# Two early expert weight pieces move ahead of the gathers; norm rows and mLSTM states move behind the last expert weights

### Which function is being tuned?

```python
for l in range(DEPTH):
    ...
    x = _layernorm(DN_ALPHA * x + mod[2] * mixer(h), ln_g[l, 0], ln_b[l, 0])
    h = x * (1.0 + mod[4]) + mod[3]
    x = _layernorm(DN_ALPHA * x + mod[5] * _hier_moe(h, ...), ln_g[l, 1], ln_b[l, 1])

def _hier_moe(h, ...):
    # comb (token, expert): the weights of the two chosen experts of the chosen group, else 0
    a = jnp.einsum("nd,edf->nef", hf, w_gate)
    u = jnp.einsum("nd,edf->nef", hf, w_up)
    hid = jax.nn.silu(a) * u * comb[..., None]
    return jnp.einsum("nef,efd->nd", hid, w_down)
```

### Which lines change?

SyncE requests the piece for `zT` as soon as the turned features are written, and the piece for `st0` as soon as that tile is free, both without waiting for the gathers; the piece for `hT` still waits for the last gather, whose source is written from it. GpSimd brings the gate rows where it did, but the norm rows of the second norm of a layer only when the last two down pieces have landed. The mLSTM states are requested behind the last two down pieces, and VectorE no longer waits for the norm rows ahead of pair 0.

```diff
+                def into_states():
+                    sp.wait_ge(S["heads_done"], l + 1)
+                    if l == 0:
+                        sp.wait_ge(S["pj_ready"], PJ_ROUTE + 1)
+                    sp.wait_ge(landed[0][1], 16 * (g0 // G + 1))
+                    sp.dma_start(early_up[2], A["w_moe"][(l * NE + G) * 3 + 1]).then_inc(landed[0][1], 16)
+                def into_features(u):
+                    sp.wait_ge(landed[u][0], 16 * (g0 // G + 1))
+                    sp.dma_start(early_up[u], A["w_moe"][(l * NE + G + u) * 3]).then_inc(landed[u][0], 16)
+                if l == 1:
+                    into_states()
                 sp.wait_ge(S["x_new"], NT * (2 * l + 1))
                 for half in (S["ht_a"], S["ht_d"]):
                     sp.wait_ge(half, NT * (2 * l + 1))
+                into_features(0)
+                if l == 0:
+                    into_states()
                 sp.wait_ge(rows_at[SC - 1], 16 * (l + 1))
-                for u in range(G):
-                    sp.wait_ge(landed[u][0], 16 * (g0 // G + 1))
-                    sp.dma_start(early_up[u], A["w_moe"][(l * NE + G + u) * 3]).then_inc(landed[u][0], 16)
-                sp.wait_ge(S["heads_done"], l + 1)
-                sp.wait_ge(landed[0][1], 16 * (g0 // G + 1))
-                sp.dma_start(early_up[2], A["w_moe"][(l * NE + G) * 3 + 1]).then_inc(landed[0][1], 16)
+                into_features(1)
...
                 bring(2, 1, 1)
-                if l == 0:
-                    sp.dma_start(st0[:, :, :], A["st_ml"]).then_inc(S["state_in"], 16)
                 with sp.Fori(3, NE // G) as i:
...
+                if l == 0:
+                    sp.dma_start(st0[:, :, :], A["st_ml"]).then_inc(S["state_in"], 16)
                 sp.wait_ge(used[2], g0 + NE)
...
-            def bring_rows(x):
+            def bring_gates(x):
                 pool.wait_ge(S["gate_st"], 32 * (x + 1))
                 pool.dma_start(gate_row[:, :, :], gate_store[x:x + 1].broadcast_to([P, 2, D])).then_inc(S["rows_in"], 16)
+            def bring_affine(x):
+                if x % 2:
+                    for u in range(G):
+                        pool.wait_ge(last_down[u], 16 * (x // 2 + 1))
                 pool.dma_start(ln_row[:, :, :], A["lnrows"][x:x + 1].broadcast_to([P, 2, D])).then_inc(S["rows_in"], 16)
...
                 if l == 0:
-                    bring_rows(1)
+                    bring_gates(1)
                     store_gate(1, 1)
...
                     pool.memset(keep[:, CH:N:P], 1.0).then_inc(S["ml_consts"], 1)
+                    bring_affine(1)
                     pool.wait_ge(S["acc_done"], 1)
...
-                    bring_rows(3)
+                    bring_gates(3)
+                    bring_affine(3)
...
-                dve.wait_ge(S["rows_in"], 32 * (2 * l + 2))
+                dve.wait_ge(S["rows_in"], 32 * (2 * l + 1) + 16)
                 keep_hidden(0)
```

More of the change, by code:

```diff
@@ L432, in backbone_step @@
         PJ_FRONT = [1, 1]
-        N_PJ_L0 = PJ_FRONT[0] + H * (PJ_HEAD + MV) - MV + 2 * NT + 2 * SC + 4
+        PJ_ROUTE = PJ_FRONT[0] + H * (PJ_HEAD + MV) - MV
+        N_PJ_L0 = PJ_ROUTE + 2 * NT + 2 * SC + 4
         PJ_END, PJ_QK = [], []
@@ L719, in _ @@
                 pool.wait_ge(S["heads_done"], l + 1)
-                bring_rows(2 * l)
+                bring_gates(2 * l)
+                bring_affine(2 * l)
                 affine(2 * l)
```

### What did one profiled run look like?

The page is one execution under the profiler, slowest core; times in us unless marked ns, Lnnn a source line. Parts: engine busy times, 40 slices in busy tenths (PEclk is TensorE's granted clock), DMA queues, the critical chain, the costliest instruction groups (busy, mean ns, idle before and its releaser), DMA issues.

```text
span 1141.2 us, 13425 instructions
## 1 busy us (share of the span) xinstructions
PE 1047.4 (92%) x4516; PEld 501.1 (44%) x4516; DVE 515.7 (45%) x1188; ACT 317.7 (28%) x546; POOL 97.3 (9%) x169
## 2 busy tenths in 40 slices
PE   6999999999988999999969999999978999999995
PEld 3444534444543333333435656645553433333442
DVE  2374232336553554555674123212765345555455
ACT  1343321222431222222233334341252122221223
POOL 4000000013230000000031000000430000000000
PEclk9999999999899999999989999999969999999998
DMA  9994447493598999999852313213468899999973
GB/s 368 421 398 184 194 194 271 172 412 145 235 359 337 416 419 421 422 422 420 347 223 117 128 58 138 74 37 119 167 256 369 312 420 422 418 418 422 422 306 115
DMA packets 51305, 328.08 MB, mean 287 GB/s; under 512 B 6144, under 2 KB 8784, under 8 KB 14528
## 3 DMA queue, kind: packets, MB, share of 16 engines
q1 hardware_dynamic: 44672, 299.92, 65.3%
q0 software_dynamic: 4832, 20.68, 4.8%
q10 hardware_dynamic: 1760, 6.94, 1.6%
HBM read 320.64 MB, written 6.88 MB: 287 GB/s over the span
## 4 chain that ended last, share of the span: by engine, by line
PE 60%; DMA 28%; DVE 5%; issue 3%; ACT 2%; SPq 2%; POOL 0%; DVEq 0%; ACTq 0%; POOLq 0%
PE bank L768 34%; DMA ring<-in_w_moe 22%; PE bank L1229 13%; DMA ring<-in_w_mod 4%; PE bank L794 3%; PE bank L1246 2%; PE bank L1253 2%; DMA ring<-in_w_out 1%; SPq L514 1%; PE bank L1288 1%; DVE zT L1919 1%; DMA region<-h_store,toki 1%; PE bank L1206 1%; DVE lstat L1922 1%; PE bank L1297 1%
## 5 line engine op out<-in xcount | busy, mean ns | idle before, releaser
L1229 PE MATMUL bank<-ring,region 128*64 128x512 f32 x976 | 225.3, 595 | 25.9 <-DMA ring<-in_w_moe 23.2
L768 PE MATMUL bank<-ring,hT 128*128 128x512 f32 x336 | 148.1, 596 | 0.0
L1229 PEld LDWEIGHTS bank<-ring,region 128*64 128x64 f32 x976 | 73.3, 137 | 147.5 <-issue 146.4
L1246 PE MATMUL bank<-ring,region 128*64 128x512 f32 x512 | 116.5, 598 | 0.9 <-ACT region L1779 0.9
L768 PEld LDWEIGHTS bank<-ring,hT 128*128 128x128 f32 x336 | 63.0, 190 | 77.8 <-issue 76.7
L768 PE MATMUL bank<-ring,region 128*128 128x512 f32 x192 | 85.4, 597 | 4.9 <-ACT region L1737 1.6
L1789 ACT ACTIVATE hi<-region 128x512 fp32r<-128x512 f32 x60 | 37.7, 630 | 169.8 <-DVE region L2375 169.8
L768 PE MATMUL bank<-hT,ring 128*128 128x384 f32 x224 | 77.5, 499 | 1.2 <-DMA ring<-in_w_in 1.2
L2370 DVE TENSOR_TENSOR region<-region,bank 128x256 f32<-128x256 f32 x32 | 13.5, 421 | 139.9 <-ACT region L1775 139.9
L1253 PE MATMUL bank<-hi,onehot 128*128 128x512 f32 x180 | 73.9, 410 | 0.0
L1253 PE MATMUL bank<-lo,onehot 128*128 128x512 f32 x180 | 70.6, 392 | 0.0
(11 more groups left out here) (355 smaller groups left out, 1288.9 us busy)
## 6 DMA issues: line engine op xcount, KB each, us to landing
ring<-in_w_moe SPq DMA_DIRECT2D x195, 1024.0 KB, 8.6
ring<-in_w_mod SPq DMA_DIRECT2D x42, 1024.0 KB, 11.1
ring<-in_w_in SPq DMA_DIRECT2D x21, 1024.0 KB, 8.1
region<-in_w_mod SPq DMA_DIRECT2D x5, 1024.0 KB, 13.8
ring<-in_w_out SPq DMA_DIRECT2D x4, 1024.0 KB, 7.3
ring<-in_w_out SPq DMA_DIRECT2D x8, 512.0 KB, 7.5
region<-gate_store POOLq DMA_DIRECT2D x4, 1024.0 KB, 7.7
region<-in_lnrows POOLq DMA_DIRECT2D x4, 1024.0 KB, 10.6
```

The costliest lines, as they stand in the source:

```text
L768: ins = pe.matmul(out, lhsT, rhs, start=start, stop=stop, skip_group_check=True)
L1229: ins = pe.matmul(bank[6][u * CAP:(u + 1) * CAP, :], xs[:, k, u * CAP:(u + 1) * CAP], places[u][:, at:at + 2 * DE], start=k == 0, stop=k = ...
L1246: ins = pe.matmul(bank[6 + y][u * CAP:(u + 1) * CAP, :], turned[:, f, u * CAP:(u + 1) * CAP], w, start=f == 0, stop=f == FE - 1, skip_grou ...
```

### How fast was the old version?

| what | before |
|---|---|
| time, median of 3 (lowest to highest) | 1143.75 us (1140.93 to 1145.75) |
| profiled execution: time, span | 1142.95 us, 1141.2 us |
| TensorE busy | 1047.4 us (92%) |
| moved by DMA | 328.08 MB, mean 287 GB/s |
| chain that ended last: TensorE, DMA | 60%, 28% |
| chain: DMA of expert weights into `ring` | 22.0% |
| DMA rate in 385 to 550 us (pairs of layer 0) | 421 GB/s |
| DMA rate in 915 to 1080 us (pairs of layer 1) | 420 GB/s |
| DMA share 300 to 310 us, 310 to 316 us (ahead of the gathers, layer 0) | 0.39, 0.26 |
| first gather issued, layer 0 and layer 1 | 312.68 us, 841.92 us |
| mLSTM states requested | 355.1 us |

### What was expected?

It took each layer's experts from pair 4 on to be bound by the weight stream. With 0 us from the stream, perhaps 1 us from the gathers and nothing added at layer ends, it predicted 1143 us, 8 times in 10 between 1136 and 1149.

### Faster or slower?

The changed kernel takes 1149.21 us (median of 20 runs, 1143.17 to 1153.87); the kernel before takes 1143.05 us (20 runs, 1138.78 to 1147.56). The medians lie 6.2 us apart. The profiled execution of the changed kernel took 1146.44 us (span 1144.7 us), 3.5 us more than the profiled one of before.

A forecast was written before the change was run, and what follows sets the result against it.

The forecast's parts named there:

- the stream of weights gains nothing: Ahead of each layer's weight-bound stretch: 4 and 3 MB moved out, 10 and 7.5 us by bytes, would gain 0 us.
- The test that the prediction drew from the two layers: Pair 2 to first long wait: 22.24 us with the states' 1 MB, 22.29 us without, so moved bytes don't count.
- the gathers gain perhaps 1 us with less beside them: At the gathers of token rows: fewer transfers beside them would save perhaps 1 us.
- the strongest way to slower: Both layers: early pieces delay token-row stores and gathers, up to 5 us each, giving about 1153 us; slower had 0.12.
- at the ends of the layers the norm rows land in a gap: At each layer's end: the moved norm rows land in a gap of the stream, so nothing is added.

### Why was the prediction wrong?

The main cause of the measured outcome: the two weight pieces that are requested ahead of the gathers delay the stores of the token rows that the gathers read. A 512 KB store took 8.0 us to land where it took 2.6 us, and the first gather started 2.60 us later behind its list of tokens in layer 0 and 1.70 us in layer 1. That is 4.3 us on the path in one execution; from the list to the first expert product it is 4.90 us. Over many runs the kernel became slower by 5.1 us (3.3 to 6.9 us), a part of which may go with a lower granted clock, as told in the last section. With the early pieces as the only change the kernel took 4.6 us more than before and lost 4.62 us between list and first product; with the early pieces put back and the rest of the change kept, the gap between list and gather was that of before in both layers and 0.07 us were lost.

Point by point:

- **That the stream of weights gains nothing: right.** The prediction said that DMA already runs dry ahead of the stretch that is bound by weights, since all places are full there. From the start of the third pair of experts to the last gate and up products layer 0 took 197.50 us before and 197.54 us after, and the DMA share fell to 0.13 and 0.12 just ahead of it. 4 MB taken out of a stretch that ends idle moved no work. Layer 1 took 198.07 us before, 199.37 us after and 197.99 us in a second execution of the changed kernel. The test that the prediction drew from the two layers, an equal way from there to the first long wait (22.24 and 22.29 us), was weaker than it looked: in layer 1 that way was 8.72 us in one execution of the changed kernel and 22.41 us in the other.
- **That the gathers gain perhaps 1 us with less beside them: wrong, and this is the step that failed.** In the sum this term stood at 1 us sooner; it measured 4.3 us later from list to gather and 4.90 us later from list to first product. The prediction counted what runs beside the gathers, and in its sum nothing for the stores ahead of them. Before the change the DMA share there was low (0.39 in 300 to 310 us, 0.26 in 310 to 316 us), but a share over 6 or 10 us does not tell whether the pieces meet the stores. In layer 0 one early piece, the one that lands in the tile `st0`, waits for the same event of TensorE, the first turned block of token rows, that sets off the stores; it was requested 1.1 us ahead of the first store in each of the three profiled executions that have the pieces ahead of the stores. In layer 1 the other one, for the tile `zT`, waits for the features out of which the rows are turned, and came 1.7 us ahead of the first store in two of them and 3.7 us in the third. So in all of them a 1 MB piece fell onto the stores, whenever these came. The prediction named this as the strongest way to slower, priced it at 5 us in each layer, and gave slower by over 0.5% a chance of 0.12. Its size came out at about 2 us a layer, because the list for the gather comes 4.3 to 5.7 us after the last store is requested in all six executions profiled, and only a landing later than that is lost. In layer 0 there was little to spare: before the change the last store landed 0.34 us ahead of the list.
- **That at the ends of the layers the norm rows land in a gap and add nothing: nearly, but not quite.** GpSimd issues the rows only after the last down pieces have landed, and 1.5 us later the pieces of the extra experts, which are worked behind the pairs, are requested. The ends took 0.9 us more in sum with the whole change, and about 1 us more with the moved rows and states as the only change; with that alone the kernel took 2.5 us more (0.2 to 4.8 us). What makes up the rest of that stays open.
- **The range missed by its upper bound.** It ended at 1149 us, and the median was 1149.21 us; a second set of runs of the same kernel gave 1147.33 us, inside it. That it came so close is luck: the way to slower that was priced at 10 us came true, at about half that price.

The stores and the weight pieces are issued by different engines, ScalarE and SyncE, and the trace shows that this doesn't keep them apart: the DMA share is 0.94 to 1.03 from 296 to 308 us while both are under way, and the store is three times slower. The Trainium skill says so in the page "DMA: Bandwidth & Descriptors", section "Issuing engines are not separate DMA queues": requests from the scalar, sync and gpsimd engines run on the same 16 DMA engines and interleave with each other. This case's trace agrees, with 8.0 against 2.6 us.

The Trainium skill's page "DMA: Bandwidth & Descriptors", section "Queues, rings and completion order", states that each DMA engine takes turns between the queues for which it has work. An estimate by it: three stores of 512 KB that take turns with as many bytes of weights are 3 MB, or 7.5 us at the 421 GB/s of the bound stretch; from the first store's request at 300.89 us that ends at 308.4 us. The last store landed at 311.89 us, 3.5 us later, so equal turns alone do not give the measured time, and no run here shows the turns themselves.

### What carries over to other kernels?

Ahead of a bound stretch, look for the moment at which its queue runs dry: here 4 MB moved from before that moment gained nothing. A free share of DMA over a stretch is not free room at a moment; look at what event releases the prefetch. If it is the one that releases a store on the path, the two meet, as they did in both layers of all three executions here. A store that is read back soon is sensitive, since its landing is a wait of its own: here, in one execution, stores that took 5.4 us longer to land cost 2.6 us in one layer and 1.7 us in the other.

### What was not expected of the hardware?

The granted clock of TensorE in the routing stretch differs from execution to execution, for reasons that these runs don't settle, and moves the gathers by more than the change does. From 293 to 302 us the kernel before was granted 0.50, the lower level (1.2 of 2.4 GHz), and the list came at 311.70 us; with the moved rows and states as the only change it was 1.00, the higher level, in the same stretch, and the list came at 307.23 us. TensorE was busy for all of the 10 us from 286 to 296 us in both. The stretch of before and then of the kernel with only the moved rows and states (engines' busy us, granted clock, DMA share, GB/s):

```profile
293.00:302.00 9.00, 9.00 (x43) 4.79 (x42) 3.67 (x18) 0.85 (x3) 3.14 (x2) 0.50 0.68 286
```

```profile
293.00:302.00 9.00, 8.20 (x69) 5.19 (x62) 5.95 (x33) 3.56 (x9) 3.11 (x2) 1.00 0.79 333
```

So the total of one profiled execution of each kernel would have hidden the cause; the gap between list and gather, read inside one execution, shows it.

The clock is also an open end of the 5.1 us. Averaged over whole executions it was 0.974 in 33 runs of the kernel before and 0.974 with only the moved rows and states, and 0.970 to 0.971 in the four sets of runs that request the pieces ahead of the last gather. Among the 33, the three runs at 0.967 or 0.968 took 1147.9 to 1150.5 us, and the six at 0.978 or more 1138.2 to 1143.6 us. So part of the 5.1 us may come through a lower clock; whether the longer wait for the gathers lowers it isn't shown.

In each of the six gather series of the three executions with the pieces ahead of the stores (two layers in each), one of the last two gathers took GpSimd 2.04 to 2.36 us to issue; in the kernel before, each gather took 0.94 to 1.12 us. No run here shows why.
